# Work moved across three phase borders of a one-core decoder step: turned state, first gate product, first half of the output projection

## Chip, cores and metric

One core of one Trainium2 chip runs the whole program. The metric is device microseconds of one execution, given as the median of three runs. Lower is better.

## What is computed

One step of a single-layer decoder trunk over 512 prompt tokens and 8 sampled tokens (520 columns), width 1024, all in fp32. Cut to what matters here:

```python
proj = x_n @ w_in                               # [u | v | rwkv columns | gate_A | gate_B]
u, v = gelu(proj[u]), gelu(proj[v])
y_a  = u * spatial_gating(head_norm(v))         # chunks of 128 tokens, causal 128x128 per head
y, wkv_new = wkv7_scan(state, r, w, k, v, ...)  # 16 heads, 64x64 state each
y_b  = (head_norm(y) + bonus) * g
merged = sigmoid(gate_A) * (y_a @ proj_a) + sigmoid(gate_B) * (y_b @ proj_b)
x  = x + merged @ w_out
x  = x + hier_moe(rms_norm(x))                  # 32 experts, top-1 group, top-2 inside it
y_out = rms_norm(x)                             # also returned: wkv_new, shift columns, v rows
```

## The kernel before

The program is five phases, each a function with its own block of instruction streams, one stream per engine, in an order written out by hand with semaphores: `phase_inputs` (the rwkv columns of the projection), `phase_chunks` (the scan, 8 chunks of 64 tokens), `phase_gating` (u, v and the spatial gating, 8 heads), `phase_merge` (gates and the two products, 16 steps) and `phase_tail` (output projection, routing, experts, final norm). A phase ends for all engines together: each engine drains, all meet, GpSimd clears the phase's semaphores, all meet again (`close` in `open_phase`, lines 113 to 115). So the engine that ends last in a phase holds back the first instruction of every engine in the next one.

`project` (line 176) is the common product: 128 output columns for 520 tokens, two halves of 260, eight k steps each. The profile shows one fp32 product as two passes, so a `project` has 32 matmul records.

**Border 1, chunks to gating.** After the last chunk TensorE runs `project` for the first v columns into `m.psv` (line 772) and then waits for the state (`s_st`) and turns it with eight transposes (line 776). ScalarE copies the turned state to `sto` (line 836), SyncE writes it out (line 966), and then the phase can end. Gating starts with `u_columns(0)`, three broadcast loads on SyncE (line 1005; VectorE waits for them at `s_row`), and the Gelu of `m.psv` on ScalarE.

**Border 2, gating to merge.** For each head h TensorE turns v, projects u of h and v of h + 1, and then runs `spatial(h)` (line 1037), which waits for VectorE's normalised v (`s_vn`). For the last head there is no v of h + 1 to project. After `spatial(7)` VectorE makes the gate and `ya` (line 1126), which ends the phase. Merge step n: gate product into `mg_psg` (line 1217), in the first four steps two sums of r and one `lora` (line 1206; the first waits for `s_gl`, the load of `mg_gl`, which is the first DMA of the phase on SyncE, line 1186), then the second product into `mg_psp` (line 1240). ScalarE makes the sigmoid of the gate, VectorE multiplies. The weights of steps 0 to 3 are loaded during gating (`load_merge`, `m.s_merge`), those of step n from `s_pp` n - 3 on.

**Border 3, merge to tail.** SyncE loads the first half of `w_out` into `w_lo` ahead of the weights of step 15, once GpSimd has updated the sample state (`s_sdone`; `w_lo` is scratch until then), and writes that state out. The tail's first DMA is the second half of `w_out` into `tl_w` (line 1520), followed by x and the weights of experts 0 to 3. TensorE's first product there is `out_part(0, 0)`, the first half of `w_out` for token tile 0 (line 1705); `out_part(0, 1)`, the second half, waits for `s_w`, the load of `tl_w`. Later SyncE loads expert k into one of seven slots when TensorE has used the slot's expert k - 7 (`s_gu`, `s_down`, lines 1544 to 1548).

Of the kernel before, what the change touches and what calls it, by code (L numbers as in the profile page):

```python
# [558 lines left out]
def phase_chunks(nc, m, a):  # L559

    ctx, sb, ps, sem = open_phase(nc)
    with ctx:
# [73 lines left out]
        def _(eng):  # L636
# [134 lines left out]
            eng.wait_ge(m.s_uv[0], 32)  # L771
            project(eng, m.psv, m.w_uv[:, 0, 0], m.xT).then_inc(m.s_v0, 1)
            for g in range(G):
                eng.wait_ge(s_st[g], NC)
                for n in range(GP):
                    last = eng.transpose(b4(bank[g][2])[0:HD, n, :], st[:, g * GP + n, :], m.ident[:, :])
                last.then_inc(s_fin, 1)

# [192 lines left out]
def phase_gating(nc, m, a):  # L971

    ctx, sb, ps, sem = open_phase(nc)
    with ctx:
# [44 lines left out]
        @block.tensor  # L1019
        def _(eng):  # L1020
            def v_columns(h):
                eng.wait_ge(m.s_uv[h % 2], (h // 2) * 32 + 32)
                eng.wait_ge(s_gv, h + 1)
                project(eng, psv, w[:, h % 2, 0], m.xT).then_inc(s_pv, 1)

            def turn_v(h):
                eng.wait_ge(s_gv, h + 2)
                eng.wait_ge(s_ve, h + 1)
                for c in range(NT):
                    eng.transpose(pst[:, c * P:(c + 1) * P], gv[:, c * P:(c + 1) * P], m.ident[:, :])  # L1030
                eng.transpose(psx[0:TS, 0:P], gv[:, TP:T], m.ident[:, :]).then_inc(s_t, 1)

            def u_columns(h):
                eng.wait_ge(s_gu, h + 1)
                project(eng, psu, w[:, h % 2, 1], m.xT).then_inc(s_pu, 1)

            def spatial(h):
                eng.wait_ge(s_vn, h + 1)
                eng.wait_ge(s_ya, h + 1)
                for c in range(NT):  # L1040
                    eng.matmul(pss[:, c * P:(c + 1) * P], vn[:, c, :], m.wst[:, h, :], start=True, stop=True)
                eng.transpose(psw[:, 0:TS], vn[0:TS, NT, :], m.ident[0:TS, 0:TS]).then_inc(s_sp, 1)

            u_columns(0)
            for h in range(NP):
                turn_v(h)
                if h:
                    u_columns(h)
                if h < NP - 1:
                    v_columns(h + 1)  # L1050
                spatial(h)

# [86 lines left out]
def phase_merge(nc, m, a):  # L1139

    ctx, sb, ps, sem = open_phase(nc)
    with ctx:
# [15 lines left out]
        psg = ps("mg_psg", [P, 2, 512])  # L1158
        psp = ps("mg_psp", [P, 2, 512])
        psl = ps("mg_psl", [P, 2, 512])  # L1160
# [24 lines left out]
        def _(eng):  # L1185
# [6 lines left out]
            for n in range(4, 2 * NP):  # L1192
                if n == 15:
                    eng.wait_ge(s_sdone, 1)
                    for e in range(2):
                        eng.dma_start(a["new_wkv_sample"][0].rearrange("b (n e) i j -> e (b n) i j", e=2)[e],
                                      m.S[HD * e:HD * (e + 1)]).then_inc(s_cv, 16)
                    eng.dma_start(m.w_lo[:, :].rearrange("p (k c) -> p k c", c=D),
                                  a["w_out"][0, 0:NK // 2 * P].rearrange("(k p) c -> p k c", p=P)).then_inc(m.s_w_out, 16)
                eng.wait_ge(s_pp, n - 3)  # L1200
                load_merge(eng, m, a, n)
            eng.wait_ge(s_cv, 32)

        @block.tensor
        def _(eng):
# [7 lines left out]
            for n in range(2 * NP):  # L1213
# [3 lines left out]
                project(eng, psg, w[:, n % 4, 0], m.xT).then_inc(s_pg, 1)  # L1217
# [31 lines left out]

        @block.scalar  # L1250
        def _(eng):
            for n in range(2 * NP):
                eng.wait_ge(s_pg, n + 1)
                if n:
                    eng.wait_ge(s_mg, n)
                eng.activation(split(g[:, :]), halves(psg), ACT.Sigmoid).then_inc(s_g, 1)
# [141 lines left out]
def phase_tail(nc, m, a):  # L1398
# [4 lines left out]
    with ctx:  # L1403
        w_hi = sb("tl_w", [P, NK // 2 * D])
# [40 lines left out]
        psA = ps("tl_psA", [P, 2, 512])  # L1445
        psB = ps("tl_psB", [P, 2, 512])
# [72 lines left out]
        def _(eng):  # L1519
            eng.dma_start(w_parts[1], a["w_out"][0, NK // 2 * P:D].rearrange("(k p) c -> p k c", p=P)).then_inc(s_w, 16)  # L1520
# [114 lines left out]
        def _(eng):  # L1635
            def out_part(j, part):
                w = w_parts[part]
                for h in range(2):
                    for k in range(NK // 2):
                        last = eng.matmul(pso[j % 2][:, h, :], m.mg[:, part * NK // 2 + k, j * P:(j + 1) * P],  # L1640
                                          w[:, k, h * 512:(h + 1) * 512],
                                          start=(part == 0 and k == 0), stop=(part == 1 and k == NK // 2 - 1))
# [61 lines left out]
            eng.wait_ge(m.s_w_out, 16)  # L1704
            out_part(0, 0)
            eng.wait_ge(s_w, 16)
# [554 lines left out]
def build(nc, a):  # L2261
# [12 lines left out]
    with whole:  # L2274
# [4 lines left out]
        m.s_v0 = whole.enter_context(nc.semaphore("s_v0"))  # L2279
        m.s_wkv = whole.enter_context(nc.semaphore("s_wkv"))  # L2280
# [11 lines left out]
        m.wgu = [t[:, 0:NK * 2 * DE].rearrange("p (n k f) -> p n k f", n=2, f=DE) for t in wide]  # L2292
        mixer, sb = scope()
        with mixer:
# [13 lines left out]
            with rwkv:  # L2308
# [3 lines left out]
                m.cum = sb("cum_all", [P, NP, NC * (CH + 1)])  # L2312
# [7 lines left out]
            m.S = mixer.enter_context(nc.sbuf_tensor("S", [P, HD, HD], F32))  # L2320
            m.w_merge = mixer.enter_context(nc.sbuf_tensor("w_merge", [P, 4, 2, NK, P], F32))
            phase_gating(nc, m, a)
            across.close()
# [8 lines left out]
            m.w_out_lo = m.w_lo[:, :].rearrange("p (k c) -> p k c", c=D)  # L2332
            phase_merge(nc, m, a)
        late, sb = scope()
        with late:
# [5 lines left out]
            merged.close()  # L2341

# [16 lines left out]
```

## Time and profile before

| | us |
|---|---|
| median of three runs (lowest, highest) | 1196.22 (1194.66, 1197.05) |
| the profiled execution, its own time | 1197.67 |
| its span, first to last instruction | 1195.9 |
| mean granted TensorE clock in it (1 is 2.4 GHz) | 0.972 |
| phases by TensorE's first instruction: inputs / chunks / gating / merge / tail | 0 / 229.6 / 449.5 / 576.0 / 826.5 |

Times inside the profile count from the start of the span. A timeline row gives start, duration, engine, line, operation, output and inputs, the count of merged instructions, and in brackets the idle time of the engine before it with what ended it. PE is TensorE's matmuls, PEld its weight loads, DVE VectorE, ACT ScalarE, POOL GpSimd, SP SyncE; a q behind the name means the engine's instruction queue (DMA issues, semaphores, drains). A row that groups matmuls is a little longer than their number times their spacing, since matmuls overlap.

### The profile page before, as it was taken

To read this page: it belongs to the slowest core of one execution; us is meant where nothing else is said; L and a number is where in the kernel's file an instruction comes from. 1 tells how busy PE (TensorE), PEld (TensorE's weight loads), DVE (VectorE), ACT (ScalarE), POOL (GpSimd) and SP (SyncE) were. 2 spreads that over 40 slices of the span, in tenths; PEclk is the share of its full clock that TensorE was granted. 3 is DMA by queue.
4 is the path that set the end of the run, shared out by engine and by line. 5 is a ranking of instruction groups with operands and counts; after the bars stand their busy time and mean duration, and the time that the engine had idled before them with its cause. 6 is when DMAs were issued, how large, how long until landed. Compare 5 with 4: busy or idle time off the path is not lost. (4 is left out here: it accounts for less than half of the span.)

```text
span 1195.9 us, 25170 instructions
## 1 busy us (share of the span) xinstructions
PE 1083.4 (91%) x10717; PEld 831.1 (69%) x10717; DVE 488.9 (41%) x1154; ACT 286.0 (24%) x571; POOL 197.3 (16%) x211
## 2 busy tenths in 40 slices
PE   5999999599989989999899999998995999976873
PEld 5888888488878878888677888885463555544541
DVE  4455555665555625555456201001444322211126
ACT  3233233245544431000153110000111111111111
POOL 4000000143544400000000058000001122211110
PEclk9999999899999999999999999999987999999997
DMA  8042231200000003229212222603957799999975
GB/s 239 8 103 55 55 85 26 75 4 4 4 5 4 5 3 111 57 71 245 66 48 71 68 73 71 211 1 122 417 237 265 300 415 415 414 416 416 417 307 214
DMA packets 114049, 183.08 MB, mean 153 GB/s; under 512 B 10369, under 2 KB 88733, under 8 KB 105242
## 3 DMA queue, kind: packets, MB, share of 16 engines
q1 hardware_dynamic: 107293, 168.59, 40.1%
q0 software_dynamic: 5168, 8.56, 2.0%
q10 hardware_dynamic: 1485, 4.39, 0.9%
q8 instruction: 85, 1.39, 0.5%
q14 instruction: 18, 0.15, 0.0%
HBM read 173.24 MB, written 17.55 MB: 160 GB/s over the span
## 5 line engine op out<-in xcount | busy, mean ns | idle before, releaser
L180 PE MATMUL rk_ps<-xT,rk_w 128*128 128x260 f32 x768 | 172.6, 385 | 0.0
L180 PEld LDWEIGHTS rk_ps<-xT,rk_w 128*128 128x128 f32 x768 | 144.6, 190 | 26.9 <-issue 2.7
L180 PE MATMUL mg_psg<-xT,w_merge 128*128 128x260 f32 x512 | 116.5, 386 | 2.7 <-PEq L115 2.7
L180 PEld LDWEIGHTS mg_psg<-xT,w_merge 128*128 128x128 f32 x512 | 98.2, 192 | 18.0 <-issue 2.7
L2102 DVE SCALAR_TENSOR_TENSOR ex_sg<-tl_psA,ex_slot_rs,ex_sg 128x128 f32<-128x128 f32 x32 | 11.2, 351 | 140.3 <-ACT ex_sg L1902 140.1
L180 PE MATMUL uv_psu<-xT,w_uv 128*128 128x260 f32 x256 | 59.1, 390 | 3.0 <-ACTq L1056 3.0
L180 PE MATMUL mg_psp<-ya,w_merge 128*128 128x260 f32 x256 | 57.6, 383 | 0.0
L180 PE MATMUL psv<-xT,w_uv 128*128 128x260 f32 x256 | 57.5, 383 | 0.0
L180 PE MATMUL mg_psp<-r_all,w_merge 128*128 128x260 f32 x256 | 57.4, 382 | 0.0
L180 PEld LDWEIGHTS uv_psu<-xT,w_uv 128*128 128x128 f32 x256 | 49.2, 195 | 10.9 <-ACTq L1056 3.3
L1374 POOL TENSOR_TENSOR S<-S,sv 128x4096 f32<-128x4096 f32 x1 | 8.9, 8866 | 284.5 <-DVE r_all L1343 284.5
L699 PE MATMUL ck_b<-ck_X,ck_V 64*64 64x64 f32 x1280 | 52.2, 223 | 3.8 <-issue 3.1
L180 PEld LDWEIGHTS mg_psp<-r_all,w_merge 128*128 128x128 f32 x256 | 48.6, 190 | 7.5
L180 PEld LDWEIGHTS psv<-xT,w_uv 128*128 128x128 f32 x256 | 48.5, 190 | 7.4
L180 PEld LDWEIGHTS mg_psp<-ya,w_merge 128*128 128x128 f32 x256 | 48.5, 190 | 7.4
L1594 POOL DMA_INDIRECT d_y<-tl_xn,ex_sidx x32 | 31.9, 996 | 121.2 <-DVE tl_xn L2106 121.2
L699 PEld LDWEIGHTS ck_b<-ck_X,ck_V 64*64 64x64 f32 x1280 | 44.2, 134 | 6.0 <-issue 5.4
L698 PE MATMUL ck_b<-ck_V,ck_X 64*64 64x64 f32 x1024 | 41.6, 222 | 6.1 <-DVE ck_V L890 3.3
L1349 DVE TENSOR_TENSOR mg_t<-mg_psp,mg_g 128x520 f32<-128x520 f32 x8 | 5.6, 699 | 99.2 <-PE mg_psp L180 99.2
L1589 POOL DMA_INDIRECT tl_xn<-d_tok,ex_gidx x17 | 17.8, 1047 | 158.6 <-DVEq L2094 88.7
L698 PEld LDWEIGHTS ck_b<-ck_V,ck_X 64*64 64x64 f32 x1024 | 36.4, 134 | 10.2 <-issue 8.7
L1902 ACT ACTIVATE ex_sg<-tl_psA,ex_slot_rs 128x128 f32<-128x128 f32 x32 | 11.8, 367 | 131.8 <-PE tl_psA L1760 131.8
(481 smaller groups left out, 1981.0 us busy)
## 6 DMA issues: line engine op xcount, KB each, us to landing
wd<-in_moe_w_down SPq DMA_DIRECT2D x15, 1024.0 KB, 24.5
rk_w<-in_w_in SPq DMA_DIRECT2D x24, 512.0 KB, 6.0
tl_x<-in_moe_w_down SPq DMA_DIRECT2D x9, 1024.0 KB, 23.7
w_uv<-in_w_in SPq DMA_DIRECT2D x16, 512.0 KB, 5.3
w_merge<-in_w_in SPq DMA_DIRECT2D x16, 512.0 KB, 4.1
xT<-in_moe_w_gate SPq DMA_DIRECT2D x5, 1024.0 KB, 20.0
xT<-in_moe_w_up SPq DMA_DIRECT2D x5, 1024.0 KB, 24.4
bonus_all<-in_moe_w_gate SPq DMA_DIRECT2D x5, 1024.0 KB, 20.1
```

Of the source, the lines that this page charges most:

```text
L180: last = eng.matmul(out[:, h, 0:TH], weights[:, k, :], xT[:, k, h * TH:(h + 1) * TH], start=(k == 0), stop=(k == NK - 1))
L698: new_z = eng.matmul(b64(bank[g][2])[own, n, :], X[at, p, :], V[at, p, :], start=True, stop=True)
L699: new_x = eng.matmul(b64(bank[g][3])[other, n, :], V[at, p, :], X[at, p, :], start=True, stop=True)
L1349: eng.tensor_tensor(split(t[:, :]), halves(psp), split(g[:, :]), ALU.mult).then_inc(s_mg, 1)
L1374: step.did(eng.tensor_tensor(m.S[:, :, :], m.S[:, :, :], over_i(wd), ALU.mult))
L1589: eng.indirect_dma_start(out=xg[:, p % 2, :], out_offset=None, in_=m.d_tok, in_offset=bass.IndirectOffsetOnAxis(ap=gidx[:, p:p + 1], axis= ...
L1594: eng.indirect_dma_start(out=m.d_y2, out_offset=bass.IndirectOffsetOnAxis(ap=rows, axis=0), in_=yo[:, x, :], in_offset=None, bounds_check= ...
L1902: eng.activation(sg[:, out, :], psg[out][:, 0:P], ACT.Silu, scale=scale).then_inc(s_sg, 1)
L2102: eng.scalar_tensor_tensor(out=sg[:, out, :], in0=psg[out][:, P:2 * P], scalar=scale, in1=sg[:, out, :], op0=ALU.mult, op1=ALU.mult).then_ ...
```

## The change

- Border 1: the transposes of the state stand ahead of the projection of the first v columns.
- Border 2: the gate product of merge step 0 is computed in the gating phase, into `m.psv`: its first half where the last head has no next v to project (before `spatial(7)`), its second half after `spatial(7)`. The merge's gate buffer is `m.psv`; ScalarE waits for `m.s_gate0` in step 0 and TensorE skips that product.
- Border 3: the first half of `w_out` is loaded ahead of the weights of step 13, not 15; the second half is loaded at the end of the merge's SyncE stream, behind the wait for the written sample state, into a buffer that the scan's `cum` and the sample state `S` used before. TensorE computes `out_part(0, 0)` at the end of the merge, into a PSUM buffer that was the merge's `mg_psl`; the tail starts with `out_part(0, 1)`.
- Buffers are shared over phases for this: `m.psv` and `m.psA` live on in the tail, `spare` holds `cum`, then `S`, then the second half of `w_out`.

```diff
@@ phase_chunks, tensor
-            eng.wait_ge(m.s_uv[0], 32)
-            project(eng, m.psv, m.w_uv[:, 0, 0], m.xT).then_inc(m.s_v0, 1)
             for g in range(G):
                 eng.wait_ge(s_st[g], NC)
                 for n in range(GP):
                     last = eng.transpose(b4(bank[g][2])[0:HD, n, :], st[:, g * GP + n, :], m.ident[:, :])
                 last.then_inc(s_fin, 1)
+            eng.wait_ge(m.s_uv[0], 32)
+            project(eng, m.psv, m.w_uv[:, 0, 0], m.xT).then_inc(m.s_v0, 1)
@@ phase_gating, tensor
+            def first_gate(half):
+                for k in range(NK):
+                    last = eng.matmul(psv[:, half, 0:TH], m.w_merge[:, 0, 0, k, :], m.xT[:, k, half * TH:(half + 1) * TH],
+                                      start=(k == 0), stop=(k == NK - 1))
+                last.then_inc(m.s_gate0, 1)
...
                 if h < NP - 1:
                     v_columns(h + 1)
+                else:
+                    eng.wait_ge(m.s_merge[0], 32)
+                    first_gate(0)
                 spatial(h)
+            first_gate(1)
@@ phase_merge
-        psg = ps("mg_psg", [P, 2, 512])
+        psg = m.psv
-        psl = ps("mg_psl", [P, 2, 512])
+        psl = m.psA
@@ phase_merge, sync
             for n in range(4, 2 * NP):
-                if n == 15:
+                if n == 13:
                     eng.wait_ge(s_sdone, 1)
...
             eng.wait_ge(s_cv, 32)
+            eng.dma_start(m.w_hi.rearrange("p (k c) -> p k c", c=D),
+                          a["w_out"][0, NK // 2 * P:D].rearrange("(k p) c -> p k c", p=P)).then_inc(m.s_w_hi, 16)
@@ phase_merge, tensor
                 if n:
                     eng.wait_ge(s_g, n)
-                project(eng, psg, w[:, n % 4, 0], m.xT).then_inc(s_pg, 1)
+                    project(eng, psg, w[:, n % 4, 0], m.xT).then_inc(s_pg, 1)
...
+            eng.wait_ge(m.s_w_out, 16)
+            eng.wait_ge(s_og, NP)
+            for h in range(2):
+                for k in range(NK // 2):
+                    last = eng.matmul(m.psA[:, h, :], m.mg[:, k, 0:P], m.w_out_lo[:, k, h * 512:(h + 1) * 512],
+                                      start=(k == 0), stop=False, skip_group_check=True)
+            last.then_inc(m.s_low0, 1)
@@ phase_merge, scalar
             for n in range(2 * NP):
-                eng.wait_ge(s_pg, n + 1)
                 if n:
+                    eng.wait_ge(s_pg, n)
                     eng.wait_ge(s_mg, n)
+                else:
+                    eng.wait_ge(m.s_gate0, 2)
@@ phase_tail
-        w_hi = sb("tl_w", [P, NK // 2 * D])
+        w_hi = m.w_hi
-        psA = ps("tl_psA", [P, 2, 512])
-        psB = ps("tl_psB", [P, 2, 512])
+        psA = m.psA
+        psB = m.psv
@@ phase_tail, sync
-            eng.dma_start(w_parts[1], a["w_out"][0, NK // 2 * P:D].rearrange("(k p) c -> p k c", p=P)).then_inc(s_w, 16)
@@ phase_tail, tensor
-            eng.wait_ge(m.s_w_out, 16)
-            out_part(0, 0)
-            eng.wait_ge(s_w, 16)
+            eng.wait_ge(m.s_w_hi, 16)
+            eng.wait_ge(m.s_low0, 1)
             out_part(0, 1)
@@ build
+        spare = sb("spare", [P, NP * NC * (CH + 1)])
+        m.w_hi = spare[:, 0:NK // 2 * D]
-                m.cum = sb("cum_all", [P, NP, NC * (CH + 1)])
+                m.cum = spare.rearrange("p (n c) -> p n c", n=NP)
-            m.S = mixer.enter_context(nc.sbuf_tensor("S", [P, HD, HD], F32))
+            m.S = spare[:, 0:HD * HD].rearrange("p (i j) -> p i j", j=HD)
+            m.psA = across.enter_context(nc.psum_tensor("tl_psA", [P, 2, 512], F32))
```

## Rows read from the trace of the kernel before

**Rows 1.** Page, busy us, share of the span and instructions of each engine.
```profile
PE 1083.4 (91%) x10717; PEld 831.1 (69%) x10717; DVE 488.9 (41%) x1154; ACT 286.0 (24%) x571; POOL 197.3 (16%) x211
```

**Rows 2.** Windows: stretch, length, busy us (count) by engine, granted clock, DMA share, GB/s.
```profile
447.00:452.00 5.00, 2.52 (x6) 2.04 (x7) 0.07 (x1) 2.00 (x3) 0.00 (x0) 0.74 0.41 123
...
576.00:580.00 4.00, 3.98 (x11) 3.27 (x12) 0.00 (x0) 1.27 (x1) 0.00 (x0) 0.62 0.73 253
...
833.50:835.60 2.10, 0.12 (x2) 0.02 (x1) 0.00 (x0) 0.00 (x0) 0.00 (x0) 1.00 1.02 414
```

**Rows 3.** The chain that ended last: start, duration, what.
```profile
835.59 7.13 PE tl_psA L1640 x16
...
1096.10 2.56 issue
```

**Rows 4.** Windows of the tail, columns as in rows 2.
```profile
876.00:881.00 5.00, 5.00 (x42) 3.70 (x42) 3.42 (x15) 2.23 (x4) 0.00 (x0) 1.00 0.00 0
...
891.00:896.00 5.00, 5.00 (x13) 2.93 (x13) 2.88 (x15) 0.00 (x0) 0.00 (x0) 0.50 1.02 428
...
966.00:976.00 10.00, 10.00 (x81) 5.77 (x79) 2.47 (x9) 1.32 (x4) 3.04 (x3) 1.00 1.02 416
```

**Rows 5.** Timeline at border 1.
```profile
445.41 1.04 PE L776 MATMUL ck_b<-ident,ck_st 128*64 128x128 f32 x8
...
447.14 0.72 SPq L966 DMA_DIRECT2D out_new_wkv_prompt<-kk_all  x1
...
449.48 8.89 PE L180 MATMUL uv_psu<-xT,w_uv 128*128 128x260 f32 x32 [3.03 <-ACTq L1056]
```

**Rows 6.** Last drain at borders 1, 2, 3: ns min/median/max, first and last start.
```profile
L562 SPq DRAIN  x1: 193/193/193, 448.1 to 448.1; - x1
...
L974 DVEq DRAIN  x1: 555/555/555, 574.7 to 574.7; - x1
...
L1142 DVEq DRAIN  x1: 10/10/10, 825.6 to 825.6; - x1
```

**Rows 7.** Timeline at border 2.
```profile
541.95 6.08 SPq L1136 DMA_DIRECT2D w_merge<-in_proj_a  x1
...
563.07 7.18 PE L180 MATMUL uv_psu<-xT,w_uv 128*128 128x260 f32 x32
...
572.04 1.16 PE L1041 MATMUL uv_pss<-wst,uv_vn 128*128 128x128 f32 x8 [1.80 <-DVE uv_vn L1114]
...
575.97 0.35 SPq L1186 DMA_DIRECT2D mg_gl<-in_g_lora_up  x1
...
576.02 8.76 PE L180 MATMUL mg_psg<-xT,w_merge 128*128 128x260 f32 x32 [2.66 <-PEq L115]
...
584.61 1.88 PE L1221 MATMUL mg_psn<-r_all,headones 128*128 128x512 f32 x4
...
586.33 1.04 PE L1209 MATMUL mg_psl<-gate_in,mg_gl 128*128 128x260 f32 x4
```

**Rows 8.** Page, DMA issues: count, KB each, median us from issue to landing.
```profile
bonus_all<-in_x_prompt SPq DMA_DIRECT2D x4, 512.0 KB, 5.3
...
tl_x<-in_x_prompt SPq DMA_DIRECT2D x4, 512.0 KB, 11.1
...
uv_sb<-in_sgu_b SPq DMA_DIRECT2D x1, 512.0 KB, 6.3
mg_gl<-in_g_lora_up SPq DMA_DIRECT2D x1, 512.0 KB, 3.3
```

**Rows 9.** Timeline at border 3.
```profile
816.67 7.18 PE L180 MATMUL mg_psp<-r_all,w_merge 128*128 128x260 f32 x32
...
826.50 7.10 PE L1640 MATMUL tl_psA<-w_lo,mg 128*128 128x512 f32 x16 [2.66 <-PEq L115]
```

**Rows 10.** Timeline of GpSimd, its last update of the sample state.
```profile
734.12 8.86 POOL L1378 TENSOR_TENSOR S<-S,w_lo 128x4096 f32<-128x4096 f32 x1
```

**Rows 11.** Timeline, a half product in the tail at the lower clock.
```profile
892.32 9.19 PE L1640 MATMUL tl_psB<-tl_w,mg 128*128 128x512 f32 x16
```

More of the change, by code:

```diff
@@ L1641, in out_part @@
                                           w[:, k, h * 512:(h + 1) * 512],
-                                          start=(part == 0 and k == 0), stop=(part == 1 and k == NK // 2 - 1))
+                                          start=(part == 0 and k == 0), stop=(part == 1 and k == NK // 2 - 1),
+                                          skip_group_check=(j == 0))
                 last.then_inc((s_lo, s_o)[part], 1)
@@ L2279, in build @@
         m.s_v0 = whole.enter_context(nc.semaphore("s_v0"))
+        m.s_gate0 = whole.enter_context(nc.semaphore("s_gate0"))
+        m.s_w_hi = whole.enter_context(nc.semaphore("s_w_hi"))
+        m.s_low0 = whole.enter_context(nc.semaphore("s_low0"))
         m.s_wkv = whole.enter_context(nc.semaphore("s_wkv"))
@@ L2319, in build @@
             m.ya = mixer.enter_context(nc.sbuf_tensor("ya", [P, NP, T], F32))
-            m.S = mixer.enter_context(nc.sbuf_tensor("S", [P, HD, HD], F32))
+            m.S = spare[:, 0:HD * HD].rearrange("p (i j) -> p i j", j=HD)
             m.w_merge = mixer.enter_context(nc.sbuf_tensor("w_merge", [P, 4, 2, NK, P], F32))
             phase_gating(nc, m, a)
-            across.close()
             early.close()
@@ L2341, in build @@
             merged.close()
+            across.close()
 def kernel(**inputs):
```

## Prediction

> **What bounds the kernel now.** I read the page first: TensorE is busy for 91% of the span [rows 1], so the question is where it stands still. The windows at the borders come next: at the start of gating its granted clock was 0.74 in the mean, at the start of the merge 0.62, which is a stretch at 1.2 GHz and the rest at 2.4; in a shorter stop in the tail it stayed at 1.00 [rows 2]. So a border can cost twice, an idle stretch and a slow restart. The chain of waits shows the tail beginning with the second half product at 835.59, and much later, among the experts, waits of some 2.6 us that no engine ends [rows 3]. There the DMA runs at 416 GB/s [rows 4]: the expert stage is bound by its weight loads. Whether time won earlier survives this was my next question. At 876 to 881 the DMA moved nothing [rows 4]: experts 0 to 3 were in, and every later load waits until TensorE has freed a slot. So the saturated stream begins at a moment that TensorE sets, and what TensorE gains ahead of it shifts the end one for one.
>
> The sums below are made against the profiled execution: span 1195.9, its own time 1197.67, so 1.77 lie around the span. The median of the runs, 1196.22, is 1.45 below that execution; I take the change in us from the span and subtract it from the median.
>
> **Border 1, state turned first.** Before, the eight transposes end at 446.45, ScalarE copies, SyncE issues the write at 447.14, and TensorE goes on at 449.48 after 3.03 idle, with a projection that takes 8.89 [rows 5] where the same one at full clock takes 7.18 [rows 7]. SyncE's drain was the last, over at 448.29 [rows 6]; from there to TensorE's start are 1.19, the fixed cost of this border. After the change transposes and projection change places; their sum, and so TensorE's end, stays at 446.45. The second group's transposes now wait for VectorE's last state update; the first group's, half of the 1.04, lie beside it, so the wait costs between 0 and that half again, and I take 0.15, since the update starts before TensorE's last chunk product ends. ScalarE's copy and SyncE's write then lie beside the 7 us of the projection; without that cover they would cost the 1.8 that they cost now. TensorE ends last, at about 446.6, and starts again at 447.8: 1.7 of idle time gone. The idle stretch falls from 3.03 to about 1.2. The row nearest to that is the 2.1 us window in the tail, where the clock held [rows 2]; so I take the clock as held and count 8.89 - 7.18 = 1.7. Bounds: 0 and 1.7. One thing moves closer: VectorE waits for three broadcast loads, the last landing 6.3 after its issue [rows 8], which with the issues ahead of it is about 455.4, and needs them when the first v is turned, about 455.9. The margin is 0.5; each us beyond it delays the first spatial product by as much. **Border 1: 3.4.**
>
> **Border 2, first gate product in gating.** Before, the last u ends at 570.25, TensorE idles 1.80 until the spatial product, which takes to 573.36 (576.02 less the 2.66 idle), and restarts at 576.02 with a gate product of 8.76; the sums follow at 584.61, the first low-rank product at 586.33 [rows 7]. VectorE was last, drained at 575.25; 0.77 later TensorE ran [rows 6, 7].
> After, in order: half a gate product, 3.6 (half of 7.18), from 570.25 to 573.85; its weights were issued by 548.0 [rows 7], over 20 us earlier, where the longest landing among the rows is 11.1 [rows 8]. Then the spatial product, 1.32, to 575.17, so 1.8 later than now. VectorE's last gate took 1.9 from there to its drain; it ends at 577.1, beside the second half gate product, which ends at 578.8 and is now last. That half covers the delay; without it the delay would cost 1.8. Plus 0.77: the merge starts at 579.5. The two sums take 1.72 (584.61 to 586.33), to 581.2.
> Now a new wait. The low-rank product needs `mg_gl`, issued as the merge's first DMA (575.97 against TensorE's 576.02 before) and landing 3.3 later [rows 7, 8]. Before, 8.6 us of gate product hid that. After, it lands at about 582.75, and TensorE stands for 1.5. Behind it on TensorE are the low-rank product and the second product of step 0, and behind those the whole merge. From 586.33 to 582.75 is 3.6 saved; without that wait it would be 5.1. ScalarE's sigmoid of step 0 is needed only by step 1's gate product and by VectorE after 7 us of second product, so its table load is covered. The first half product has not run in this place before: its price lies between 3.6 and, at the lower clock of the row of 8.76 with its mixed clock, 4.4. I take 3.6, since TensorE works without a stop ahead of it. **Border 2: 3.6.**
>
> **Border 3, first half of the output projection.** Before, the last product starts at 816.67 and ends at 823.84; after 2.66 idle the first half product runs from 826.50 for 7.10 [rows 9], then TensorE waits 2.0 for the second half of `w_out`, whose product starts at 835.59 [rows 3]. After, the half product follows at once, to 830.95; 0.9 for the border (the last drain at 825.6, TensorE at 826.50 [rows 6, 9]) and the second half starts at 831.85, its weights loaded long before. Saved: 835.59 - 831.85 = **3.7**. VectorE's last merge work lies beside the half product. What is late next: the first x tile, which VectorE adds to the finished product at 831.85 + 7.1 = 839.0. Its load is now first in SyncE's tail queue; the same load at the kernel's start landed in 5.3 [rows 8], so about 837.6 with its issue, 1.4 to spare. The expert loads start 5.4 later against TensorE and have 2 MB less ahead of them, 5.0 at 416 GB/s: even, and hidden by the silent stretch at 876.
>
> **What SyncE is moved past.** At step 13 SyncE now waits for GpSimd's state update, which ended at 742.98 [rows 10]. Queued behind that wait are the state's write (2 MB), the first half of `w_out` (2 MB) and then the weights of step 13 (1 MB). TensorE needs those at 781.6 (816.67 less two steps of 14.0 and a product of 7.0). An x tile issued right behind a 2 MB load landed after 11.1 instead of 5.3 [rows 8], so a load waits for what is ahead of it on the queue. The Trainium skill (DMA: Bandwidth & Descriptors, Queues, rings and completion order) says that each DMA engine consumes one issuer's descriptors in ring order, which speaks against putting two large transfers ahead of weights with a due time; these two rows agree with it. By that rule the weights land behind all of the 5 MB, otherwise sooner; the rival on the slower side below is priced with the later of the two. All three are 5.2 MB, 12.6 at 416 GB/s, and so in by about 756: 25 us early, cost 0. The second half of `w_out` waits for the written state and for nothing that TensorE does late; it has 50 us.
>
> **Sum.** 3.4 + 3.6 + 3.7 = 10.7. Span 1185.2, the same execution 1187.0, the median 1185.5.
>
> **Rivals.**
> *The clock falls anyway.* At border 2 TensorE now has two stops, 0.8 and 1.5, with 1.7 of work between them, and at border 1 one of 1.2. Before, 1.3 of work between stops of 1.80 and 2.66 went with a clock of 0.62 [rows 2, 7]. If one border restarts at 1.2 GHz it loses about 1.7 (8.89 against 7.18): 1187.2; both, 1188.9. Against: each stop is shorter than the 2.1 of rows 2 that left the clock at 1.00.
> *The tail is bound by its loads from its start.* Then border 3 gives nothing, since the later start of the stream and the missing 2 MB cancel: 1189.2. Against: the silent stretch [rows 4].
> *The tail's slow stretch moves.* At 891 to 896 the clock was 0.50 [rows 4] with TensorE busy, and a half product took 9.19 [rows 11] against 7.10 [rows 9]. What comes before it there is small work, and shifts with everything else; if it happens not to fall, 2.1 more are won: 1183.4.
> *Slower: the wait for GpSimd decides.* It does once GpSimd ends later than 781.6 - 12.6 = 769.0, 26 us after the row; from then on TensorE stops one for one at step 13, and from 779.7 on the whole gain is eaten. Five updates of at most 8.86 [rows 10], 44 us in all, would have to take twice as long: end 787, stop 18, net +7.3, 1203.5. Nothing in the change gives GpSimd more to do.
> *It doesn't do what it says.* The borders are paid by another engine than the one relieved, for instance SyncE's waits for its writes: then border 1 keeps its 3.4 and the median is 1188.9.
>
> **How the numbers follow.** Forecast, 1184 to 1187: 0.60. Clock at one or both borders: 0.19. Tail's slow stretch gone: 0.09. Tail bound by loads: 0.05. Border 1 not relieved: 0.03. Slower: 0.02. The rest, 0.02, is a new wait of 8 to 11 us that I don't see. The range takes in the clock cases at both borders and the tail's better case, with 1 us at either end for the runs' own spread (2.4 in all): 1182.4 to 1190. A measurement tells about 0.2%, 2.4 us, from no change: faster 0.96, same 0.02, slower 0.02.
>
> **What would show it.** Border 1 right: about 1.2 idle ahead of the first u product, and that product at 7.2. Border 2 right: sums at about 9 us after the last u ends, then a stop of about 1.5 ended by `mg_gl`; wrong if the stop is ended by the half gate product's weights or the clock there is under 0.9. Border 3 right: the second half product 8.0 after the last merge product ends, with no wait for a load; wrong if VectorE's first add waits for x. In the expert stage the DMA should run at the same 416 GB/s, all of it about 10.7 earlier; if its waits grow by what the borders gave, the second rival holds.

## The result and the profile after

The changed kernel takes 1186.8 us (median of 10 runs) against 1196.1 for the kernel before beside it: ratio 0.9928, 95% interval 0.9908 to 0.9947, that is 6.3 to 11.0 us less. One of the ten runs took 3785.48 us at a granted clock of 1.00; nothing on record says why, the ratio leaves it out, and the median of the other nine is 1185.9. A second comparison, below, gave 0.9901 [0.9876, 0.9925]. The forecast of 1185.5 lies within the first interval (1185.1 to 1189.8); one term of its sum (border 1) came out smaller in the first trace, and the price of one transfer was wrong.

The profiled execution after has a span of 1184.1 against 1195.9. Border 1 in its timeline (start, duration, engine, line, operation, output and inputs, count, in brackets the idle time ahead and what ended it); these rows answer to [rows 5]:

```profile
448.61 7.28 PE L180 MATMUL uv_psu<-xT,w_uv 128*128 128x260 f32 x32 [1.25 <-ACTq L1066]
...
457.21 0.89 DVE L1099 BATCH_NORM_STATS2 uv_st<-uv_pst 128x6 f32<-128x128 f32 x4 [8.60 <-DMA uv_sb<-in_sgu_b]
...
464.86 1.16 PE L1041 MATMUL uv_pss<-wst,uv_vn 128*128 128x128 f32 x8 [1.41 <-DVE uv_vn L1124]
```

The stop fell from 3.03 to 1.25 and the first u product from 8.89 to 7.28, as forecast. The second row is new: VectorE's statistics end a wait on a load, the last broadcast row, and the first spatial product stands 1.41 for VectorE where it stood 0.67 before. That product in the kernel before, and then the load in the changed kernel (size and us from issue to landing, 6.3 in [rows 8]):

```profile
466.61 1.16 PE L1041 MATMUL uv_pss<-wst,uv_vn 128*128 128x128 f32 x8 [0.67 <-DVE uv_vn L1114]
```

```profile
uv_sb<-in_sgu_b SPq DMA_DIRECT2D x1, 512.0 KB, 7.3
```

Border 2, the same view; it answers to [rows 7]:

```profile
561.32 7.18 PE L180 MATMUL uv_psu<-xT,w_uv 128*128 128x260 f32 x32
568.34 3.67 PE L1046 MATMUL psv<-xT,w_merge 128*128 128x260 f32 x16
571.84 1.05 PE L1041 MATMUL uv_pss<-wst,uv_vn 128*128 128x128 f32 x8
...
572.98 3.77 PE L1046 MATMUL psv<-xT,w_merge 128*128 128x260 f32 x16
577.57 1.96 PE L1233 MATMUL mg_psn<-r_all,headones 128*128 128x512 f32 x4 [0.81 <-PEq L115]
580.76 1.15 PE L1221 MATMUL tl_psA<-gate_in,mg_gl 128*128 128x260 f32 x4 [1.25 <-DMA mg_gl<-in_g_lora_up]
```

Each half gate product takes 3.7, the border 0.81 instead of 2.66, and the sums begin 9.1 after the last u product ends. Then comes the foretold stop, ended by `mg_gl`.

Border 3, the same view, with VectorE's first use of an x tile; it answers to [rows 9] and to the first line of [rows 3]:

```profile
818.22 7.03 PE L1266 MATMUL tl_psA<-w_lo,mg 128*128 128x512 f32 x16
826.33 7.10 PE L1661 MATMUL tl_psA<-spare,mg 128*128 128x512 f32 x16 [1.08 <-PEq L115]
...
833.54 1.23 DVE L1988 TENSOR_TENSOR tl_x<-tl_psA,tl_x 128x1024 f32<-128x1024 f32 x1 [6.45 <-PE tl_psA L1661]
```

Neither half product waits for a load, and VectorE's wait is ended by TensorE, not by the x tile. The windows (stretch, length, busy time and count of PE, PEld, DVE, ACT, POOL, then granted clock, DMA share, GB/s); they answer to [rows 2, 4]:

```profile
448.00:452.00 4.00, 3.39 (x15) 2.96 (x16) 0.07 (x1) 1.89 (x2) 0.00 (x0) 1.00 0.51 132
576.00:584.00 8.00, 5.95 (x23) 3.82 (x22) 5.13 (x4) 3.75 (x5) 0.00 (x0) 1.00 0.57 151
882.00:886.00 4.00, 4.00 (x6) 1.57 (x6) 3.36 (x18) 0.00 (x0) 0.00 (x0) 0.59 0.99 415
966.00:976.00 10.00, 10.00 (x76) 5.46 (x74) 2.43 (x4) 1.52 (x4) 3.04 (x3) 1.00 1.02 416
```

The clock is 1.00 at borders 1 and 2, where it was 0.74 and 0.62, and the expert stage loads at the same 416 GB/s. The first expert product starts at 914.09 instead of 924.65, 10.6 earlier. The silent stretch of the DMA, on which the forecast rests that gains reach the end, is still there but shorter; before, and then after, in the longest windows of whole us in which nothing moved:

```profile
876.00:886.00 10.00, 10.00 (x56) 6.01 (x56) 8.05 (x31) 2.23 (x4) 0.00 (x0) 1.00 0.00 0
```

```profile
871.00:876.00 5.00, 5.00 (x13) 2.14 (x12) 4.66 (x17) 0.00 (x0) 0.00 (x0) 1.00 0.00 0
```

The next table splits the spans of all fourteen profiled executions, in us, at six instants of TensorE's timeline: the end of its work ahead of border 1; the first spatial product (border 1); the end of the last u product, 103.64 later in every trace, and the first second product of the merge (border 2); the end of the merge's last product (the merge); the start of the second half output product (border 3); the first expert product (the tail); the end of the span (the rest). "Lost" belongs to the tail: the sum, over the 2 us windows that touch it, of length times one minus the granted clock. Windows cut at the tail's own ends give 0.1 to 1.0 less, 7.2 to 13.0.

| kernel | start | border 1 | border 2 | merge | border 3 | tail | lost | rest |
|---|---|---|---|---|---|---|---|---|
| before | 446.45 | 20.16 | 16.96 | 236.63 | 11.75 | 89.06 | 11.3 | 271.25 |
| after | 447.37 | 17.49 | 13.25 | 236.64 | 7.94 | 87.76 | 10.2 | 270.01 |
| e1 border 1 alone | 445.91 | 16.77 | 18.42 | 236.64 | 11.20 | 84.81 | 7.8 | 270.02 |
| e2 border 2 alone | 444.74 | 20.03 | 13.26 | 236.64 | 10.94 | 86.52 | 9.0 | 271.23 |
| e3 border 3 alone | 445.59 | 20.24 | 17.15 | 236.63 | 7.95 | 88.52 | 11.9 | 268.98 |
| e4 `mg_gl` early | 445.20 | 16.77 | 11.74 | 236.63 | 7.94 | 90.38 | 13.5 | 270.80 |
| e5 changed again | 445.27 | 16.82 | 13.38 | 236.63 | 7.95 | 86.15 | 8.2 | 269.66 |
| e6 first half back | 447.35 | 16.75 | 13.31 | 236.64 | 11.29 | 89.65 | 11.6 | 271.07 |
| e7 second load back | 443.66 | 16.75 | 13.26 | 236.64 | 16.18 | 87.10 | 9.9 | 268.57 |
| e8 wait split | 444.57 | 16.85 | 11.74 | 236.64 | 7.94 | 89.09 | 11.5 | 271.34 |
| e9 longer stop | 445.40 | 19.88 | 13.60 | 236.64 | 7.94 | 88.60 | 10.1 | 269.41 |
| e10 step 11 | 448.05 | 16.75 | 13.43 | 250.94 | 7.94 | 85.40 | 8.1 | 271.05 |
| e11 step 10 | 445.79 | 16.76 | 13.24 | 265.14 | 7.94 | 86.70 | 8.3 | 269.79 |
| e12 step 15 | 446.23 | 16.75 | 13.32 | 236.64 | 7.94 | 90.64 | 13.4 | 269.84 |

From before to after the 11.8 of the spans is: start +0.9, border 1 -2.7, border 2 -3.7, border 3 -3.8, tail -1.3, rest -1.2. The three borders give 10.2; the other columns also differ between kernels that are alike there, so a single trace's start, tail and rest are not put down to the change.

### The profile page after: what moved, and what is told of

Read it like the earlier page. It is cut to its first block and busy times, and to the rows that moved or that the text cites. A ratio compares the mean times of both kernels' runs of the same rounds, so it can differ in the third digit from the quotient of the medians.

```text
span 1184.1 us, 25171 instructions
## 1 busy us (share of the span) xinstructions
PE 1077.9 (91%) x10717; PEld 826.7 (70%) x10717; DVE 489.2 (41%) x1154; ACT 286.4 (24%) x571; POOL 197.3 (17%) x211
## 5 line engine op out<-in xcount | busy, mean ns | idle before, releaser
L180 PE MATMUL psv<-xT,w_merge 128*128 128x260 f32 x480 | 107.7, 383 | 0.0
L180 PEld LDWEIGHTS psv<-xT,w_merge 128*128 128x128 f32 x480 | 91.1, 190 | 13.9
L1396 POOL TENSOR_TENSOR spare<-spare,sv 128x4096 f32<-128x4096 f32 x1 | 8.8, 8850 | 277.8 <-DVE r_all L1365 277.8
L698 PEld LDWEIGHTS ck_b<-ck_V,ck_X 64*64 64x64 f32 x1024 | 36.6, 134 | 11.3 <-issue 9.9
L1923 ACT ACTIVATE ex_sg<-tl_psA,ex_slot_rs 128x128 f32<-128x128 f32 x32 | 11.8, 368 | 131.7 <-PE tl_psA L1781 131.7
L890 DVE TENSOR_TENSOR ck_V<-psv,levels 128x256 f32<-128x256 f32 x40 | 17.0, 424 | 63.3 <-PE psv L685 63.0
```

The source lines that it names most:

```text
L180: last = eng.matmul(out[:, h, 0:TH], weights[:, k, :], xT[:, k, h * TH:(h + 1) * TH], start=(k == 0), stop=(k == NK - 1))
L698: new_z = eng.matmul(b64(bank[g][2])[own, n, :], X[at, p, :], V[at, p, :], start=True, stop=True)
L890: eng.tensor_tensor(V[:, grp(g), :], b64(bank[g][1]), m.levels[:, lv + 1, :].unsqueeze(1).to_broadcast([P, GP, CH]), ALU.mult)\
L1923: eng.activation(sg[:, out, :], psg[out][:, 0:P], ACT.Silu, scale=scale).then_inc(s_sg, 1)
```

## The experiments

Each kernel's ratio is to the kernel before beside it on the same chip. e1 to e4, e5 to e8 and e9 to e12 ran on three different chips, so of all runs only e6 to e8 have the changed kernel itself beside them.

**e1, border 1 alone.** The kernel before with this edit only:

```diff
-            eng.wait_ge(m.s_uv[0], 32)
-            project(eng, m.psv, m.w_uv[:, 0, 0], m.xT).then_inc(m.s_v0, 1)
             for g in range(G):
...
                 last.then_inc(s_fin, 1)
+            eng.wait_ge(m.s_uv[0], 32)
+            project(eng, m.psv, m.w_uv[:, 0, 0], m.xT).then_inc(m.s_v0, 1)
```

> The kernel before with border 1 alone: projection and transposes change places, nothing else. Theory A, the forecast's mechanism less what the trace of the changed kernel took off it: the stop ahead of the first u product is 1.2, that product takes 7.2 to 7.3, and from the end of TensorE's last chunk product to the first spatial product pass 25.6 instead of 28.25, since VectorE's statistics wait some 0.6 longer for a broadcast row; 2.7 less than before, 1193.5. Theory B, the forecast as it stood: the rows land in time, 3.4 less, 1192.8. Rival: the stop is shorter but the clock falls all the same, and the first u product takes 8.9: 1.0 to 1.7 less, 1194.8. A second question is read from the trace: the chunk stage of the changed kernel ended 0.9 later. If that comes from where its tiles lie (the third border moves two of them), it is absent here; if it is a difference from one execution to the next, it may stand here or not.

Measured: 0.9974 [0.9956, 0.9991], 1.1 to 5.3 less. In the trace border 1 gives 3.4 (20.16 to 16.77): the row landed 5.2 after its issue and the spatial product waits 0.68, so the forecast's 3.4 is what the border gives when the row is in time. The late end of the chunk stage is absent here (start 445.91); it is also absent in e5, the changed kernel itself (445.27), and back in others (448.05 in e10), so it varies between executions and is no part of the change. At border 2, which this kernel leaves as it was, 1.5 went back. The timeline and the windows there:

```profile
572.10 10.20 PE L180 MATMUL mg_psg<-xT,w_merge 128*128 128x260 f32 x32 [2.67 <-PEq L115]
```

```profile
568.00:574.00 6.00, 3.22 (x14) 2.65 (x15) 1.78 (x5) 1.28 (x1) 0.00 (x0) 0.77 0.20 45
574.00:580.00 6.00, 6.00 (x20) 4.88 (x19) 0.00 (x0) 0.00 (x0) 0.00 (x0) 0.66 0.63 163
```

The same gate product behind the same stops took 8.76 before and 10.20 here, by a longer stretch at the lower clock. What an unrelieved border costs is not fixed.

**e2, border 2 alone, and e3, border 3 alone.** Each is the kernel before with the lines of the diff that concern the one border.

> The kernel before with border 2 alone: the gate product of step 0 in gating. Theory A: from the end of the last u product to the first second product of the merge pass 13.4 instead of 17.0, with a stop of 0.8 at the border and one of 1.2 to 1.5 ended by the load of mg_gl, clock 1.00: 3.6 less than before, 1192.6. Rival: the clock falls because of two stops in a row; then 1.7 come back, 1194.3. Rival: the gate product slows gating's end by its own length, since VectorE ends the stage and is late by the spatial product's delay: 1.8 less at most, 1194.4.

> The kernel before with border 3 alone: output weights and first half output product in the merge, and the state's write and its wait moved from step 15 to step 13. Theory A: from the end of the last merge product to the second half output product pass 8.0 instead of 11.75, the expert stage runs at the same 416 GB/s and all of it is earlier: 3.7 to 3.8 less, 1192.4; 5.1 less if the slow stretch of the tail is also shorter by 1.3, as it was in the profiled execution of the changed kernel. Rival: the expert stage is bound by its loads from the tail's start, and the end does not move: 1196. Rival: the wait for GpSimd at step 13 holds up the merge's weights: slower than 1196, with a stop of TensorE ahead of step 13's gate product.

Measured: e2 0.9962 [0.9945, 0.9979], 2.5 to 6.6 less; e3 0.9975 [0.9957, 0.9993], 0.8 to 5.1 less. Border 2 gives 3.7 (16.96 to 13.26) with a stop of 1.26 for `mg_gl` and no fall of the clock, so both its rivals fall. Border 3 gives 3.8 (11.75 to 7.95). The merge takes 236.63 as before, so the earlier wait for GpSimd holds up no weights. The tail and the rest behind border 3 are 88.52 and 268.98, not longer than before: the gain reaches the end, and the rival in which the loads bound the tail from its start falls. The three alone add up to 3.1 + 4.5 + 3.0 = 10.6.

**e4, `mg_gl` loaded in gating.** The changed kernel with:

```diff
             for n in range(4):
                 load_merge(eng, m, a, n)
+            eng.dma_start(m.gl[:, :], a["g_lora_up"][0]).then_inc(m.s_gl, 16)
```

and the same load taken out of the merge.

> The changed kernel with the load of mg_gl moved from the merge's start into gating, behind the first four steps' weights. Theory: the stop of 1.25 at border 2 goes, and the end moves by as much, 1.25 less than the changed kernel: about 1185.6 where the changed kernel has 1186.8 and the kernel before 1196.1. Rival: what is late next is something else at that place (ScalarE's first sigmoid, VectorE), and the stop stays under another name: no change against the changed kernel, 1186.8.

Measured: 0.9888 [0.9864, 0.9913], 1183.5 us. The stop is gone; the low-rank product follows the sums:

```profile
574.68 1.96 PE L1233 MATMUL mg_psn<-r_all,headones 128*128 128x512 f32 x4 [0.81 <-PEq L115]
576.47 1.04 PE L1221 MATMUL tl_psA<-gate_in,gl 128*128 128x260 f32 x4
```

Border 2 is 11.74 against 13.25 to 13.6 in the traces that load it late: 1.5 won, and nothing else is late there. The ratio is the best measured, but its interval overlaps those of the changed kernel, so a gain of the whole kernel is not shown. In its trace the tail is 90.38, 2.6 more than in the first trace of the changed kernel, which hides the 1.5 there.

**e5, the changed kernel again**, beside the same runs of before as e6 to e8.

> The changed kernel itself, unaltered, on the same chip and beside the same runs of the kernel before as the next three. The three borders alone gave 3.1, 4.5 and 3.0 us; if they add up, 10.6 less than the kernel before, 1185.6. If a gain of one border is lost to another, less than the largest two together, 7.6: 1188.6. The trace is to show whether the broadcast row that was 0.6 late in the first profile is late again; it landed after 6.3, 7.3, 5.2 and 5.2 in the four traces so far, and is late from about 6.6 on.

Measured: 0.9901 [0.9876, 0.9925], 9.0 to 14.8 less. With the first comparison it lies around the singles' sum of 10.6: the borders add up within what the intervals can tell. The row landed after 6.6 and the spatial product waited 0.73, just at the edge. The tail took 86.15, 4.2 less than in e4. The half product that carries it, in e5 and then in e4, with the same products ahead of it:

```profile
879.13 7.11 PE L1661 MATMUL psv<-spare,mg 128*128 128x512 f32 x16
```

```profile
878.00 9.84 PE L1661 MATMUL psv<-spare,mg 128*128 128x512 f32 x16
```

**e6, the first half product back behind the border**, its weights still loaded early:

```diff
-            eng.wait_ge(m.s_w_out, 16)
-            eng.wait_ge(s_og, NP)
-            for h in range(2):
...
-            last.then_inc(m.s_low0, 1)
...
+            eng.wait_ge(m.s_w_out, 16)
+            out_part(0, 0)
-            eng.wait_ge(m.s_low0, 1)
             out_part(0, 1)
```

> The changed kernel with the first half output product put back behind the border; the weights' loads stay early. Theory, border 3 made of two parts: the half product covers the border's 2.66 less 0.9, and the early load removes a wait of 2.0. Then putting the product back gives up 1.8: the border's stop is 2.7 again, both halves follow each other without a wait for a load, from the last merge product to the second half pass 9.8, and the kernel is 1.8 slower than the changed one. Rival: the whole gain comes from the product's place, and 3.8 are given up. Rival: the whole gain comes from the load, and nothing is given up.

Measured: 0.9916 [0.9894, 0.9938] against 0.9901 beside it, 1.8 in the centres, which the intervals don't tell from 0 or from 3.8. The trace says more:

```profile
820.34 8.80 PE L1653 MATMUL tl_psA<-w_lo,mg 128*128 128x512 f32 x16 [2.66 <-PEq L115]
828.98 7.03 PE L1653 MATMUL tl_psA<-spare,mg 128*128 128x512 f32 x16
```

The stop is 2.66 again, the second half follows without a wait, and 3.35 are given up: 1.65 as expected and 1.7 because the half product ran partly at the lower clock. In the kernel before, the load wait of 2.0 stood behind this product and could take such a fall up: in e1, where border 3 is as before, the product took 8.71, the second half followed without a wait, and the border took 11.20.

**e7, the second half of the output weights loaded in the tail again**, the half product left in the merge:

```diff
             eng.wait_ge(s_cv, 32)
-            eng.dma_start(m.w_hi.rearrange("p (k c) -> p k c", c=D),
-                          a["w_out"][0, NK // 2 * P:D].rearrange("(k p) c -> p k c", p=P)).then_inc(m.s_w_hi, 16)
...
+            eng.dma_start(m.w_hi.rearrange("p (k c) -> p k c", c=D),
+                          a["w_out"][0, NK // 2 * P:D].rearrange("(k p) c -> p k c", p=P)).then_inc(m.s_w_hi, 16)
             for j in range(NT):
```

> The changed kernel with the second half of the output weights loaded in the tail again, as its first DMA; the first half product stays in the merge. Theory: the tail then begins with nothing for TensorE to do until that load lands, 9.2 after its issue as in the kernel before, so the second half product starts 9 later than in the changed kernel, and the product's move alone is worth less than nothing: 9 slower than the changed kernel, that is about the time of the kernel before plus 0 to 1, 1196. Rival: the silent stretch of the DMA later in the tail takes the delay up, and the kernel is only some 2 slower than the changed one.

Measured: 0.9967 [0.9949, 0.9985], 7.9 slower in the centres than e5 beside it. The second half product:

```profile
830.13 9.40 PE L1661 MATMUL tl_psA<-spare,mg 128*128 128x512 f32 x16 [9.32 <-DMA spare<-in_w_out]
```

Border 3 is 16.18: 8.2 more than in the changed kernel and 4.4 more than in the one before, and the product itself is slow after the stop. Moving the product alone would have lost; the early load makes the move worth something. The rival with 2 us falls.

**e8, e4 with VectorE's wait split** (no wait ahead of the statistics, two rows awaited ahead of the multiplication, the third ahead of the gate):

```diff
-            eng.wait_ge(s_row, 48)
...
+                    eng.wait_ge(s_row, 32)
...
+                    eng.wait_ge(s_sb, 16)
```

> The kernel with mg_gl loaded in gating, and in addition VectorE's wait for the three broadcast rows split: no wait ahead of its statistics, the first two rows awaited ahead of the multiplication that reads them, the third ahead of the first gate. Theory: the first spatial product waits 0.67 for VectorE whatever the rows' landing, between 5.2 and 7.3, is; against the kernel with mg_gl alone that is 0.7 in executions in which the third row lands after 7.3 and nothing in those after 5.2 or 6.3, so 0 to 0.7 faster than that one. Rival: VectorE's two added waits cost as much as they save, and the first spatial product waits longer than 0.7 in every execution.

Measured: 0.9893 [0.9872, 0.9915], no different from e4. The third row landed after 5.6 and the spatial product waited 0.75, so this trace doesn't show the case for which the edit is meant. The wait is 0.07 longer than e4's 0.68, with a row in time in both, so a small price of the added waits isn't excluded either.

**e9, border 1's stop made longer** by nine unused copies on ScalarE:

```diff
+            eng.wait_ge(m.s_v0, 1)
+            for n in range(9):
+                eng.activation(junk[:, n, :], m.ident[:, 0:HD], ACT.Copy)
```

> The changed kernel with nine more copies on ScalarE at the end of the chunk stage, behind the projection; they compute nothing that is used, and only make border 1's stop about as long as it was in the kernel before. Theory: the length of the stop is what brings the clock down; with 2.9 to 3.1 instead of 1.25 the first u product takes 8.9 again instead of 7.2 to 7.3, and both together, 1.8 and 1.7, come back: 3.5 slower than the changed kernel, with the way from the end of the last transpose or product to the first spatial product at 20.2 instead of 16.8. Rival: the clock fell there for what ran ahead of the stop, the short transposes, which are no longer last; then the product stays at 7.2 and only 1.8 come back.

Measured: 0.9938 [0.9917, 0.9960]. The u product and the windows around it:

```profile
448.08 8.97 PE L180 MATMUL uv_psu<-xT,w_uv 128*128 128x260 f32 x32 [2.68 <-ACTq L1070]
```

```profile
445.00:449.00 4.00, 1.32 (x5) 0.80 (x4) 0.07 (x1) 2.34 (x10) 0.00 (x0) 0.95 0.00 0
449.00:453.00 4.00, 4.00 (x13) 3.18 (x12) 0.00 (x0) 0.97 (x2) 0.00 (x0) 0.62 0.73 281
```

The order of the products is the changed kernel's, with a full projection ahead of the stop; in this trace the longer stop alone brings the clock down, and 3.1 of border 1's 3.4 come back. By the ratios it is 3.6 slower in the centres than e12, which ran beside it and in which no difference from the changed kernel is seen; the two intervals overlap a little. So the short transposes ahead of the stop were not needed for the fall, and that rival goes. Whether they made it likelier stays open: ahead of border 3's half product, behind a full product too, a stop of 2.66 brought the clock down in two traces of four.

**e10, e11 and e12, the wait for the sample state at step 11, 10 and 15:**

```diff
-                if n == 13:
+                if n == 11:
```

> The changed kernel with the wait for the sample state, its write and the first half of the output weights at step 11 instead of 13. Theory, the mechanism of the slower rival: GpSimd ends at about 737.5, the weights of step 11 land behind 5 MB some 14 to 15 later, about 752, and TensorE needs them at 748.1; a stop of about 4, one for one in the end, 4 slower than the changed kernel. Rival: the loads share the DMA engines and the weights overtake the larger transfers; they land 5 to 9 after their issue, 747 to 751, and the stop is 0 to 3.

> The same with step 10. Theory: the same landing, about 752, against a need at 734.1: a stop of 18, of which TensorE gets nothing back, 18 slower than the changed kernel and some 7 slower than the kernel before; the clock falls in that stop and adds about 1.7. Rival, as for step 11: a stop of 13 to 17.

> The same with step 15, where the kernel before has it. Theory: the move from step 15 to step 13 is worth nothing by itself; the output weights' first half is issued at about 765 instead of 739 and the second half after it, both in well before 818, and the time is the changed kernel's. Rival: the second half of the output weights now comes too late, and the second half product waits for it.

Measured: e10 1.0016 [0.9994, 1.0038], e11 1.0093 [1.0071, 1.0114], e12 0.9908 [0.9885, 0.9931]. Both theories for e10 and e11 were too low, and their rivals, in which the weights overtake, lower still. SyncE's issues and TensorE's stop in e10, then the stop in e11:

```profile
737.68 1.14 SPq L1206 DMA_DIRECT2D out_new_wkv_sample<-spare  x2
738.86 2.64 SPq L1208 DMA_DIRECT2D w_lo<-in_w_out  x1
741.54 2.25 SPq L1145 DMA_DIRECT2D w_merge<-in_w_in  x1
743.84 8.70 SPq L1146 DMA_DIRECT2D w_merge<-in_proj_b  x1
...
759.92 9.77 PE L180 MATMUL psv<-xT,w_merge 128*128 128x260 f32 x32 [11.55 <-DMA w_merge<-in_proj_b]
```

```profile
757.41 10.01 PE L180 MATMUL psv<-xT,w_merge 128*128 128x260 f32 x32 [25.51 <-DMA w_merge<-in_proj_b]
```

From SyncE's start to TensorE's restart pass 22.2 in both (737.68 to 759.92, 735.21 to 757.41), not 14 to 15. The merge is longer by the stop and a slow restart, 14.3 and 28.5. The windows of the changed kernel in the same stretch say why:

```profile
737.50:741.50 4.00, 4.00 (x20) 3.46 (x19) 0.58 (x1) 0.23 (x1) 0.03 (x1) 1.00 0.95 197
741.50:745.50 4.00, 4.00 (x20) 3.46 (x19) 0.00 (x0) 0.38 (x1) 0.00 (x0) 1.00 0.93 213
745.50:749.50 4.00, 4.00 (x20) 3.48 (x19) 1.12 (x2) 0.00 (x0) 0.00 (x0) 1.00 0.76 196
749.50:753.50 4.00, 4.00 (x20) 3.48 (x19) 0.27 (x1) 0.00 (x0) 0.00 (x0) 1.00 0.98 321
753.50:757.50 4.00, 4.00 (x20) 3.46 (x19) 0.00 (x0) 0.60 (x1) 0.00 (x0) 1.00 1.10 334
757.50:761.50 4.00, 4.00 (x20) 3.46 (x19) 0.00 (x0) 0.00 (x0) 0.00 (x0) 1.00 1.15 282
```

While the state is written and the output weights begin to come in, the DMA engines are nearly as busy as in the expert stage (share 0.95 against 1.02) but move half as much. The weights behind them come slowly as well: 282 GB/s at a share of 1.15. SyncE's own issue of the step's second load takes 8.70.

Of the 28.5 of e11's merge the end shows less: the borders give 10.9 of it back, which leaves 17.6, and the median is 11.1 slower than before (8.5 to 13.6). In the trace, 13.1 slower, what is missing is a tail shorter by 2.4, a rest by 1.5 and a start by 0.7. For the remaining 2 of the median no cause was sought.

The loads land in the order of their issue: the output weights 17.4 after 738.86, at 756.3, the step's weights last, at 759.9. The rule of the Trainium skill (DMA: Bandwidth & Descriptors, Queues, rings and completion order) that the prediction set beside this term, descriptors of one issuer consumed in ring order, agrees. In e12 no difference is seen, in the time or at border 3 (7.94): the move of the wait from step 15 to 13 is worth nothing by itself. The first half of the output weights was issued there at 749.39, not at about 765 as expected.

## Why the prediction was right, and where it was not

**Border 1: 3.4 forecast, 2.7 in the first trace, 3.3 to 3.4 in the nine others that have the edit and no added stop.** Stop, restart and clock were as worked out (1.25 against 1.2; 7.28 against 7.2), and e9 showed in one trace that at this border the stop's length carries the clock's share. The step that failed is the margin: "The margin is 0.5; each us beyond it delays the first spatial product by as much." The landing of 6.3 was one row of one execution; over the fourteen traces it lay between 5.2 and 7.3. In e5 a landing of 6.6 cost 0.06, so the margin was nearer 0.3; the 7.3 of the first trace used it up and 0.7 more, one for one as told. The wait for VectorE's last state update, taken as 0.15, showed no cost.

**Border 2: 3.6 forecast, 3.7 measured.** The stop for `mg_gl` was 1.25 where 1.5 was forecast; e4 confirmed that nothing else stood behind it. The half product's price and the drain that ends last were right.

**Border 3: 3.7 forecast, 3.8 measured.** e6 and e7 split it: without the early load the product's move loses 4.4, without the move the load's wait still goes but the longer stop stays. The gain reached the end, as the silent stretch of [rows 4] had said; e11 shows it most strongly, from the other side: there the second half product began 17 us later than before, and the tail and the rest together took 3.8 less, which is within the spread of these columns.

But the working on the expert loads is wrong: they "start 5.4 later against TensorE and have 2 MB less ahead of them, 5.0 at 416 GB/s: even". They start 5.4 later on the clock; TensorE is 3.7 earlier at the same time, so against TensorE it is 9.1, less 5.0. The 4.1 that are left come out of the silent stretch, whole us of which went from 10 to 5. The stretch was long enough, so nothing was lost by it. What is left of it, some 5 us by an estimate from these windows, bounds what another gain behind border 3 could bring; that was not tested.

**The sum.** 10.7 forecast; the three borders gave 10.2 in the first trace and 10.7 in e5. The 11.8 between the first two spans is more than that because the tail and the rest were 2.5 shorter in that execution, as they also are between kernels that are alike there: luck, not the change.

**The clock rival** held in none of ten traces at border 1 and eleven at border 2 with the new stops (nine of these have both of border 2's stops, e4 and e8 only the first). At the old ones the clock fell in four of four at border 1 (2.68 to 3.04) and three of three at border 2 (2.66 to 2.67).

**The tail's slow stretch**, a rival with a chance of 0.09, was the wrong picture. It is not one state of the changed kernel but differs between executions: the tail takes 84.8 to 90.6, and nearly one for one with what the clock withheld (7.8 to 13.5 in the column beside it). Of the columns in which like kernels differ it is the widest (5.8, against 4.4 at the start and 2.8 in the rest).

**What SyncE is moved past** was rightly put at cost 0, with a wrong price for the loads. "All three are 5.2 MB, 12.6 at 416 GB/s" took the rate from the expert stage; e10 and e11 measured 22.2. The margin at step 13 was therefore not 25 but 16, and the slower rival's point lies 9.6 earlier than told. In the first trace the step's last load, issued at 743.72, landed 16.2 later, at 759.9; TensorE needed it at 776.14:

```profile
w_merge<-in_proj_b SPq DMA_DIRECT2D x1, 512.0 KB, 16.2
```

```profile
776.14 7.18 PE L180 MATMUL psv<-xT,w_merge 128*128 128x260 f32 x32
```

The trace of the kernel before held a nearer row: there too the first half of the output weights was issued behind the state's write, and landed 19.0 after its issue. The two are 4.2 MB, which at 416 GB/s would be 10.1:

```profile
w_lo<-in_w_out SPq DMA_DIRECT2D x1, 2048.0 KB, 19.0
```

The rival's mechanism is real: e10 ate the gain and e11 more than that.

## What to carry to other kernels

At a border between stages, count the idle stretch and the slow restart apart: the first shrinks by moving independent work to its end, the second went at borders 1 and 2 when the stop got short (1.25 and less). Move the weights with the work, since a product brought forward without its load lost 4.4 here. A margin taken from one landing is worth no more than the spread of that landing, and a transfer's price has to come from a row of the same kind of transfer, not from the fastest stage.

## What the runs showed of the hardware

TensorE's clock stayed at 1.00 over border stops of 0.8, 1.08 and 1.25 in every trace (11, 9 and 10), and fell to 1.2 GHz with stops of 2.68 to 3.04 at border 1 (4 of 4) and of 2.66 to 2.67 at border 2 (3 of 3). With 2.66 ahead of border 3's half product it fell in two of four traces (e1 and e6, not in before and e2): the same stop goes either way, and its length alone doesn't decide. The product in e1 and then in e2:

```profile
824.02 8.71 PE L1640 MATMUL tl_psA<-w_lo,mg 128*128 128x512 f32 x16 [2.66 <-PEq L115]
```

```profile
820.96 7.10 PE L1652 MATMUL tl_psA<-w_lo,mg 128*128 128x512 f32 x16 [2.66 <-PEq L115]
```

In the tail, with the same products ahead of it, a half product ran at 7.11 in one execution and at 9.84 in another; what decides was not tested.

The DMA engines can be busy at 0.95 and move 197 GB/s: this was the write of the sample state, against 416 at 1.02 for expert weights. Behind it one DMA issue held SyncE for 8.7 to 9.4 (9.40 in the first trace of the changed kernel, 8.70 in e10) where the same issue took 0.58 at other steps; in e12 it was 3.49.
